# Forgetting attention: gate bias and causal mask added by VectorE instead of TensorE

## What was changed

The bias and mask products of TensorE are dropped, with `identr`, `identb` and the two-part `fbias`. The cumulated gates are stored to DRAM once. GpSimd's queue spreads one head's row over 128 partitions of SBUF (three buffers, one head ahead), and GpSimd adds the causal mask to the two diagonal blocks. VectorE adds the result in place to the scores in PSUM before it takes the maxima. ScalarE waits for the store before it writes over the cumulated gates.

```diff
             def fox(n):
                 if n < HH:
                     out = aux(("fs", n))
-                    pe.matmul(out[:, 0:P + S], identr[:, n:n + 1].to_broadcast([P, P]), fbias[:, :], start=True, stop=False)
-                    diagonal = out[:, 0:P + S].rearrange("p (n c) -> p n c", n=3)[:, 0:3:2, :]
-                    pe.matmul(diagonal, identb[:, :], causal[:, :, :], start=False, stop=False)
                     for tt in range(TT):
                         o = out[:, 0:P] if tt == 0 else out[:, P:P + S]
-                        mm = pe.matmul(o, fqT[:, n, tt * P:(tt + 1) * P], fox_tokens(fkT, n, *range(tt + 1)), start=False, stop=(tt == TT - 1))
+                        mm = pe.matmul(o, fqT[:, n, tt * P:(tt + 1) * P], fox_tokens(fkT, n, *range(tt + 1)), start=True, stop=True)
...
+            def store_biases(u):
+
+                if u == UNIT["win2"] + 13:
+                    sync.wait_ge(sem("fcum_ready"), 1)
+                    for c0, w in ((0, P), (P, S)):
+                        sync.dma_start(fcum_dram[:, c0:c0 + w], fcum[0:HH, 0:w]).then_inc(fcum_stored, 16)
...
+            def spread_bias(h):
+
+                if h == 1:
+                    pool.wait_ge(aux_done, AUX["lv", 1, 128, 0][0] + 1)
+                elif h == HALF + 1:
+                    pool.wait_ge(aux_done, AUX["fs", HALF - 1][0] + 1)
+                elif h:
+                    pool.wait_ge(sem("fox_max"), TT * (h - 1))
+                pool.dma_start(bias_home(h)[:, :], fcum_dram[h].partition_broadcast(P)).then_inc(fbias_landed[h % 2], 16)
+
+            def mask_bias(h):
+
+                pool.wait_ge(fbias_landed[h % 2], 16 * (h // 2 + 1))
+                d = bias_home(h)[:, :].rearrange("p (n c) -> p n c", n=3)[:, 0:3:2, :]
+                pool.tensor_tensor(d, d, causal[:, :, :], ALU.add).then_inc(fbias_masked, 1)
...
+                    pool.wait_ge(fcum_stored, 32)
+                    pool.wait_ge(consts1_landed, 16 * CONSTS1)
+                    for h in range(HH + 1):
+                        if h < HH:
+                            spread_bias(h)
+                        if h:
+                            mask_bias(h - 1)
...
-                if u == 8:
-                    act.wait_ge(sem("fcum_ready"), 1)
-                    for c0, w in ((0, P), (P, S)):
-                        act.activation(fbias[0:FROWS, c0:c0 + w], fcum[:, 0:w], ACT.Copy).then_inc(sem("fcum_high"), 1)
...
                     elif what == "i":
+                        act.wait_ge(fcum_stored, 32)
                         scaled("win2", j, hi_[:, :, c])
...
                 for n in FOX_SLOT[u]:
                     if n < HH:
                         src = aux(("fs", n))
+                        vec.wait_ge(fbias_masked, n + 1)
+                        step(vec.tensor_tensor(src[:, 0:P + S], src[:, 0:P + S], bias_home(n)[:, :], ALU.add))
+                        settle()
                         for tt in range(TT):
                             c0, c1 = (0, P) if tt == 0 else (P, P + S)
                             ins = vec.tensor_reduce(small["negmax"][:, n, tt:tt + 1], src[:, c0:c1], AX_X, ALU.max, negate=True)
...
-                if u == 8:
-                    vec.wait_ge(sem("fcum_high"), 2)
-                    r = slice(FROWS - HH, FROWS)
-                    for c0, w in ((0, P), (P, S)):
-                        vec.tensor_tensor(fbias[r, c0:c0 + w], fcum[r, 0:w], fbias[r, c0:c0 + w].bitcast(F32), ALU.subtract)\
-                            .then_inc(sem("fcum_rest"), 1)
```

More of the change, by code:

```diff
@@ L258, in build @@
         for name, shape, dt in (
-            ("ident", [P, P], F32), ("identb", [P, P], BF16), ("causal", [P, TT, P], BF16),
+            ("ident", [P, P], F32), ("causal", [P, TT, P], BF16),
             ("levelmask", [P, MASKS], U8),
@@ L262, in build @@
             ("recips", [P, TT * len(NORMS)], F32), ("moments", [P, TT, 12], F32),
-            ("meanvar", [P, TT, 2], F32), ("identr", [P, HH], F32R), ("eps", [P, 2 + 2 * TT], F32), ("negmax", [P, HH, 2], F32),
+            ("meanvar", [P, TT, 2], F32), ("eps", [P, 2 + 2 * TT], F32), ("negmax", [P, HH, 2], F32),
             ("expsum", [P, HH, 2], F32), ("crossref", [P, TT * HALF], F32)):
@@ L266, in build @@
             at = -(-marks[name][1] // 32) * 32
-        identr = small["identr"]
         partsum = small["eps"][:, 2:2 + 2 * TT].rearrange("p (a t) -> p a t", a=2)
-        ident, identb, causal = small["ident"], small["identb"], small["causal"]
+        ident, causal = small["ident"], small["causal"]
         levelmask = small["levelmask"]
@@ L367, in build @@
         at_rest = place("at_rest", [P, KC, S], F32R, area)
-        fbias = place("fbias", [P, P + S], F32R, area + 62 * KB)
+        fbias = [place(f"fbias{n}", [P, P + S], F32, area + k * KB) for n, k in enumerate((62, 28, 54))]
         junk_m = place("junk_m", [P, TT, NB], F32, area + 8 * KB)
@@ L463, in build, with bias_home @@
         eps_ready = sem("eps_ready")
+        fcum_dram = nc.dram_tensor("fcum_rows", (HH, P + S), F32, kind="Internal").ap()
+        fcum_stored, fbias_masked = sem("fcum_stored"), sem("fbias_masked")
+        fbias_landed = [sem(f"fbias_landed{n}") for n in range(2)]
+        def bias_home(h):
+            return fbias[0 if h % 2 == 0 else 1 + h // HALF]
         fox_blocked, fox_stored = sem("fox_blocked"), sem("fox_stored")
@@ L475, in build @@
         rope_landed = sem("rope_landed")
-        CONSTS1, CONSTS2 = 8, 4
+        CONSTS1, CONSTS2 = 8, 3
         ROOT_ORDER = (("ret", 0),) + tuple((name, tt) for names in (
@@ L596, in load @@
                 turn_probabilities(u)
+                store_biases(u)
             def turn_fox(u):
@@ L722, in _ @@
             pool.dma_start(wf_raw[:, :, :], dram["w_flog"].rearrange("p (k n) -> p k n", k=KC)).then_inc(consts2_landed, 16)
-            pool.dma_start(identb[:, :], dram["c_identb"]).then_inc(consts2_landed, 16)
             def clear_scores(hf):
@@ L1215, in _ @@
                             pe.wait_ge(fox_landed[2 + k], 4 * 16)
-                        pe.wait_ge(sem("fcum_rest"), 2)
-                        pe.wait_ge(consts1_landed, 16 * CONSTS1)
-                        pe.wait_ge(consts2_landed, 16 * CONSTS2)
                     fox(n)
@@ L2305, in _ @@
             ffn("upA", "downA", "ffn1_pre", "win2")
-            vec.tensor_tensor(identr[:, :], ident[:, 0:HH], ident[:, FROWS - HH:FROWS], ALU.add).then_inc(sem("identr_ready"), 1)
             vec.wait_ge(sem("wf_high"), 1)
@@ L2455, in _ @@
                     vec.wait_ge(aux_taken[AUX["flog", 1][1]], AUX["flog", 1][2] + 1)
-                    step(vec.memset(fbias[:, :].bitcast(F32), 0.0))
                     settle()
@@ L2773, in constants @@
     tok = ORDER
-    out = {"c_ident": np.eye(P, dtype=f32), "c_identb": np.eye(P, dtype=f32).astype(np.dtype("bfloat16"))}
+    out = {"c_ident": np.eye(P, dtype=f32)}
     at = tok.reshape(TT, P)
```

## The program it belongs to

```python
def fox_attention(q, k, v, f_logit):
    """logit[t,s] = q.k/sqrt(dh) + sum_{s<j<=t} log f_j, s<=t."""
    scale = 1.0 / math.sqrt(dh)
    c = jnp.cumsum(jax.nn.log_sigmoid(f_logit.astype(jnp.float32)), axis=1).transpose(0, 2, 1)
    ...
        s = jnp.einsum('bhqd,bkhd->bhqk', qi, k32) * scale
        s = s + ci[..., None] - c[:, :, None, :]
        s = jnp.where(kpos[None, :] <= qpos[:, None], s, -jnp.inf)
        p = jax.nn.softmax(s, axis=-1)
        return jnp.einsum('bhqk,bkhd->bqhd', p, v32)
```

## Where the time went without the edit

| what | value |
|---|---|
| time, median of 3 runs | 1057.98 us |
| profiled execution, its own time | 1057.25 us |
| its span | 1055.4 us |
| TensorE / VectorE / ScalarE / GpSimd busy | 1047.5 / 750.2 / 593.8 / 75.5 us |
| chain that ended last: TensorE, VectorE, ScalarE | 90%, 4%, 2% |
| 634 to 690 us (the eight heads): TensorE, VectorE, ScalarE, GpSimd busy | 56.00, 47.26, 29.47, 0.00 us |
| 690 to 740 us: the same four | 50.00, 38.91, 26.63, 2.86 us |
| granted TensorE clock in both stretches | 1.00 |
| 500 to 700 us: ScalarE's `fp` waits for VectorE's `negmax` | 12.8 us, 5 times |
| 500 to 700 us: ScalarE's `gate` waits for VectorE's `gate` | 18.3 us, 4 times |

### Profiler output for the unedited kernel

One profiled execution on the slowest core, in us unless ns is written; L12 is line 12 of the kernel. 1 busy time (PEld: TensorE's weight loads), 2 busy tenths in 40 slices (PEclk: granted clock), 3 DMA queues, 4 the chain that ended last, 5 costly groups with the idle time before them and its releaser, 6 DMA issues.

```text
span 1055.4 us, 12979 instructions
## 1 busy us (share of the span) xinstructions
PE 1047.5 (99%) x4971; PEld 875.6 (83%) x4971; DVE 750.2 (71%) x898; ACT 593.8 (56%) x794; POOL 75.5 (7%) x59
## 2 busy tenths in 40 slices
PE   9999999999999999999999999999999999999997
PEld 7888888888888888888888888888889988888886
DVE  5768778885786676467986878868778666767642
ACT  6573776764484645448754545554366657565531
POOL 1200000000000000000454600000000000000000
PEclk9999999999999999999999999999999999999999
DMA  9944999986488777555547855979975345777741
GB/s 355 399 131 172 302 298 291 303 259 197 176 276 248 241 232 233 183 207 192 160 160 226 241 172 169 285 243 334 318 246 186 118 166 208 238 244 230 247 161 40
DMA packets 94765, 239.68 MB, mean 227 GB/s; under 512 B 14785, under 2 KB 39537, under 8 KB 94577
## 3 DMA queue, kind: packets, MB, share of 16 engines
q1 hardware_dynamic: 91136, 227.32, 66.9%
q0 software_dynamic: 3136, 11.23, 2.9%
q10 hardware_dynamic: 432, 0.33, 0.1%
HBM read 218.38 MB, written 20.45 MB: 226 GB/s over the span
## 4 chain that ended last, share of the span: by engine, by line
PE 90%; DVE 4%; ACT 2%; DMA 2%; issue 2%; SPq 0%; DVEq 0%; ACTq 0%
PE ps L810 21%; PE ps L808 21%; PE ps L809 21%; PE ps L845 5%; PE ps L847 5%; PE ps L846 5%; DVE rest L1936 1%; PE ps L942 1%; PE ps L1132 1%; ACT high L1363 1%; PE ps L1248 1%; PE ps L1250 1%; PE ps L1249 1%; DMA mk_blocked<-mem_turned 1%; DMA mem_turned<-mk_blocked 1%
## 5 line engine op out<-in xcount | busy, mean ns | idle before, releaser
L1936 DVE TENSOR_TENSOR rest<-raw,high 128x2048 fp32r<-128x2048 f32 x129 | 294.3, 2297 | 78.2 <-ACT high L1363 77.7
L808 PE MATMUL ps<-high,xt_high 128*128 128x512 f32 x824 | 324.6, 394 | 0.2 <-DVE rest L1936 0.2
L810 PE MATMUL ps<-high,xt_rest 128*128 128x512 f32 x824 | 320.9, 389 | 0.0
L809 PE MATMUL ps<-rest,xt_high 128*128 128x512 f32 x824 | 320.8, 389 | 0.0
L1363 ACT ACTIVATE high<-raw 128x2048 fp32r<-128x2048 f32 x129 | 244.3, 1910 | 67.8 <-DMA raw<-in_units_dram 67.7
L810 PEld LDWEIGHTS ps<-high,xt_rest 128*128 128x128 f32 x824 | 154.7, 188 | 32.3
L808 PEld LDWEIGHTS ps<-high,xt_high 128*128 128x128 f32 x824 | 154.8, 188 | 31.8 <-DVE rest L1936 0.6
L809 PEld LDWEIGHTS ps<-rest,xt_high 128*128 128x128 f32 x824 | 154.8, 188 | 31.1
L1941 DVE SCALAR_TENSOR_TENSOR rest<-raw,wgain,high 128x512 fp32r<-128x512 f32 x176 | 119.0, 746 | 35.4 <-ACT high L1367 35.4
L1367 ACT ACTIVATE high<-raw,wgain 128x512 fp32r<-128x512 f32 x176 | 110.9, 716 | 9.1 <-DMA raw<-in_units_dram 9.0
L1623 ACT ACTIVATE act<-ps,recips 128x256 f32<-128x256 f32 x44 | 18.4, 470 | 85.0 <-PE ps L810 85.0
(11 more groups left out here) (365 smaller groups left out, 1450.7 us busy)
## 6 DMA issues: line engine op xcount, KB each, us to landing
raw<-in_units_dram SPq DMA_DIRECT2D x350, 512.0 KB, 4.7
gv_turned<-gv_blocked SPq DMA_DIRECT2D x11, 512.0 KB, 5.6
gv_t<-gv_turned SPq DMA_DIRECT2D x44, 128.0 KB, 4.1
turned<-blocked SPq DMA_DIRECT2D x22, 256.0 KB, 5.3
hid_t<-turned SPq DMA_DIRECT2D x88, 64.0 KB, 4.1
raw<-in_units_dram SPq DMA_DIRECT2D x8, 256.0 KB, 5.2
fp_turned<-fpT SPq DMA_DIRECT2D x8, 192.0 KB, 2.7
fpT<-fp_turned SPq DMA_DIRECT2D x32, 48.0 KB, 3.6
```

The source lines that it names most:

```text
L808: pe.matmul(out, sh, wh, start=first, stop=False)
L809: pe.matmul(out, sh, wr, start=False, stop=False)
L810: mm = pe.matmul(out, sr, wh, start=False, stop=last)
L1936: vec.tensor_tensor(rest[:, slot, c], raw[:, slot, c], high[:, slot, c].bitcast(F32), ALU.subtract).then_inc(unit_rest, 1)
```

## Forecast, written ahead of the run

TensorE was taken to bound the kernel, 56.00 us busy in the heads' 56 us. VectorE's 5.5 us delay against 2.0 us of slack puts TensorE 3.5 us behind, its 2.4 us saving spent waiting: 1057.98 + 3.5, about 1061.3 us, range 1056.5 to 1063.8.

## Measured

The edit hardly moved the run time (+0.26%).

The changed kernel takes 1059.83 us (median of 18 runs, 1058.02 to 1061.28), the kernel before 1057.11 us in the same 18 rounds. The ratio is 1.0026 with a 95% interval of 1.0020 to 1.0033: 2.7 us slower. The profiled execution took 1060.03 us, its span is 1058.2 us, 2.8 us more than the span before.

A forecast was written before the change was run, and what follows sets the result against it.

The forecast's parts named there:

- TensorE saves 2.4 us: In the eight heads, taking out TensorE's bias and mask products saves 0.30 us a head, 2.4 us for eight.
- VectorE is delayed by 5.5 us: Before branch A, VectorE's additions (4.5 us) and GpSimd's mask additions (1 us) delay at_rest by 5.5 us, to about 701.0.
- a slack of 2.0 us: Second at_rest ends near 695.5 and TensorE begins branch A's products, which need it, at 697.5: 2.0 us of slack.
- An addition with its ordering takes 0.56 us: VectorE in each head: a 128x384 addition with one operand in PSUM, about 0.5 us, with ordering 0.56 us, 4.5 us in all.
- No gap of VectorE takes this up: Between heads VectorE waits only for ScalarE's exponentials (1.60 us), which wait for VectorE's maxima and gates; each addition delays the cycle.
- GpSimd's mask additions slow VectorE by 1 us: In the heads, GpSimd's elementwise mask additions hold VectorE up by 1 us for all eight together.
- Branch A waits for at_rest: After the heads, TensorE would be ready at 695.1 but waits for at_rest until about 701.0, ending 3.5 us behind.
- most of what VectorE delays has units of slack: Around the heads, VectorE's other delayed results reach TensorE with units of slack; only at_rest, with 2.0 us, has not.
- no gap that gives time back: After branch A starts, TensorE stays full, so no later gap recovers the 3.5 us.

## Looking back

### Why the prediction was right

The forecast was slower by 3.3 us, 1061.3 us against 1057.98 us, from three terms: TensorE saves 2.4 us, VectorE is delayed by 5.5 us, and at the start of branch A (the projection after the heads) a slack of 2.0 us turns this into a wait. Added up the terms give 3.5 us and 1061.5 us; the 1061.3 us is a small slip. The measured loss is 2.7 us (1059.83 us against 1057.11, ratio 1.0026, 1.0020 to 1.0033).

The main cause is VectorE's eight additions. They take 4.7 us of VectorE's time ahead of `at_rest`, the operand that it makes for branch A, where there were 2.0 us of slack, and TensorE stands still for at_rest or for something else that VectorE makes late. Put alone into the kernel before, with TensorE's products and no other part of the change, the additions gave a ratio of 1.0028 (1.0016 to 1.0039), the whole loss. Left out of the changed kernel, they took it away: 0.9998 (0.9983 to 1.0014).

- *TensorE saves 0.30 us a head, 2.4 us in all.* Right. The heads are 0.28 to 0.34 us shorter (6.12 us instead of 6.45 without value products, 6.80 instead of 7.08 with them). With these products left out and nothing put in, though, the kernel gained only 1.7 us (1054.58 us against 1056.31, ratio 0.9986), since branch A then already waited 0.19 us for at_rest.
- *An addition with its ordering takes 0.56 us.* Near: 0.59 us, eight times, 4.7 us instead of 4.5.
- *No gap of VectorE takes this up, since ScalarE's exponentials wait for VectorE's own maxima.* Right. VectorE's gap before the reciprocal stayed 1.60 us, and the probabilities of the last head came 4.16 us later after those of the first than they had. That VectorE waits for nothing else there was not so: three times in the heads it also waits 0.44 us for ScalarE's rounded weights, but these gaps stayed 0.44 to 0.45 us too.
- *GpSimd's mask additions slow VectorE by 1 us.* This is the term that was mis-sized: it was 0.2 us. Of all VectorE's steps in the heads one was visibly longer, the first head's scaling, 0.77 us instead of 0.55. In another place GpSimd itself was held up, as these lines of the changed kernel's timelines show:

```profile
657.91 2.75 POOL L802 TENSOR_TENSOR fbias<-fbias,causal 128x256 f32<-128x256 f32 x1 [1.31 <-DMA fbias<-fcum_rows]
```

```profile
657.88 2.25 DVE L1964 TENSOR_TENSOR rest<-raw,high 128x2048 fp32r<-128x2048 f32 x1
660.05 0.56 DVE L2494 TENSOR_TENSOR ps<-ps,fbias 128x384 f32<-128x384 f32 x1
```

  The mask addition, 0.68 to 0.69 us in four of the eight heads, took 2.75 us beside a VectorE operation with two inputs in SBUF that had started 0.03 us ahead of it, while VectorE's own durations stayed at 2.25 and 0.56 us. With VectorE's additions left out the mask addition started first at this place, and VectorE paid:

```profile
657.26 0.67 POOL L802 TENSOR_TENSOR fbias<-fbias,causal 128x256 f32<-128x256 f32 x1 [1.19 <-DMA fbias<-fcum_rows]
```

```profile
657.36 2.72 DVE L1964 TENSOR_TENSOR rest<-raw,high 128x2048 fp32r<-128x2048 f32 x1
```

  The Trainium skill, page "SBUF — State Buffer", section "Who interferes with whom", states that VectorE and GpSimd share a port pair which one of them holds for a whole instruction, and that a VectorE instruction with at most one input in SBUF, outside its two-port modes, stays out of it. By that rule the additions, with one input in PSUM, are never held up, and this trace agrees: 555 to 559 ns for all eight, one of them during GpSimd's operation.
- *Branch A waits for at_rest.* Right as the limit, wrong as the only wait. VectorE's delay of 5.0 us (eight times 0.59 us and the 0.2 us above, instead of 5.5 us), less the slack of 2.0 us, makes 3.0 us. In three kernels branch A did wait for at_rest: 2.53 us with the additions alone in the kernel before, 1.4 us with one spread instead of eight, 0.6 us with the loads of the turned probabilities moved ahead in the queue. In these three branch A began 2.9 to 3.0 us later after the first product of the heads than in the kernel before. In the profiled execution of the changed kernel another wait came first. The prediction said that most of what VectorE delays has units of slack. The turned probabilities (`fpT`) of heads 1, 2 and 4, which TensorE needs for the value products, had not: their loads stand in SyncE's queue behind stores and loads that wait for VectorE, among transfers that keep the DMA engines 90% and more busy. TensorE waited 5.1 us for them, lost another 1.7 us at half clock, and came to branch A 2.1 us after at_rest was ready (699.1).

That the size came out so near is in part luck. In the profiled execution of the changed kernel the way from the first product of the heads to branch A took 66.5 us instead of 61.4: 5.1 us more, where the sum has 3.5 us. Most of what brings this down to the 2.8 us between the two spans stands nowhere in the sum. This execution was already 0.9 us ahead of the one before after 46 us; two kernels that have the code of the kernel before there were 0.6 and 0.8 us ahead too, so that is how executions differ. Ahead of the heads it gained 0.5 us (from 520.54 to 533.24, 12.70 us, where it was 13.23 from 521.39 to 534.62): a wait of 0.24 us, shown below from the kernel before, is gone. The three kernels in which ScalarE and VectorE still prepare the bias for TensorE have this wait, the four others have not.

```profile
521.39 1.06 PE L1132 MATMUL ps<-hqk 128*128 128x128 f32 x8
...
528.14 1.16 PE L1132 MATMUL ps<-hqk 128*128 128x128 f32 x8 [0.24 <-DVE hqk L2372]
```

And it gained 0.5 us from 745.54 to 789.11 (43.57 us instead of 44.06), behind the start of branch A, where the prediction saw no gap that gives time back: a wait of 0.25 us for VectorE's `rest` at 774.93 is gone as well.

The two waits do not add up in full: what is waited for fpT is not waited for at_rest any more. Without eight spreads, or with the fpT loads moved ahead, less was waited for fpT, and both kernels still had a ratio of 1.0022. So at_rest sets a floor to the loss, 3.0 us up to branch A, and the waits for fpT with the half clock behind them count only as far as they exceed it: 2.1 us in the profiled execution of the changed kernel. How often they do is not shown, as each kernel has one trace; the 18 executions of the changed kernel took 1058.0 to 1061.3 us.

### What to carry to other kernels

Before work moves from a full engine to one that seems to have room (47 of 56 us busy here), look for the point where the full engine next needs the other's result, and read the slack there: here 2.0 us, smaller than the 5.0 us of added work and even smaller than the 2.4 us saved. An engine whose idle time is spent waiting for answers to its own results has no room for work that stands ahead of those results, whatever its busy share says. And when a wait is removed without gain, as here with one spread instead of eight and with the loads moved ahead in the queue, look for the next wait on the same delayed chain.

### What the hardware showed that was not expected

TensorE's clock fell to half after some short waits and not after others. It fell after waits of 2.11 us (changed kernel, granted clock 0.79 from 685 to 690 us), 2.33 us (loads of fpT moved ahead in the queue, 0.80 from 675 to 680 us) and 2.53 us (additions alone in the kernel before, 0.66 from 700 to 705 us), at a cost of 1.6 to 1.7 us each. It did not fall after 1.96 us (changed kernel without the additions) or after 2.65 us (one spread instead of eight). The windows of TensorE for the kernel with the additions alone, then for the one with one spread:

```profile
695.00:700.00 5.00, 2.47 (x13) 1.00 0.64 203
700.00:705.00 5.00, 5.00 (x17) 0.66 0.91 295
705.00:710.00 5.00, 5.00 (x25) 1.00 0.42 127
```

```profile
665.00:670.00 5.00, 3.02 (x15) 1.00 1.05 249
670.00:675.00 5.00, 4.33 (x20) 1.00 0.74 262
```

So the length of a wait alone doesn't tell what it costs. The Trainium skill, page "TensorE: Matmul & The Clock Gate", section "What's actually happening", states that the array runs at 1.2 or 2.4 GHz, set by how busy it was shortly before. The products 0.43 us apart in the dip and 0.23 us outside agree with the two levels. The changed kernel's executions differ in this too: the two with a mean granted clock of 1.000 over the kernel took 1058.93 and 1059.07 us, the four with 0.996 took 1061.05 to 1061.28 us.
